# Idle SBUF places lent to a weight stream, and another spread of gate work over the attention chunks

### What is the reference?

```python
h = rms_norm(x, norm_mix_g)
q_n, kc, vc, ksl, vsl, kw, vw, g_n, q_d, k_d, v_d, g_m = split(h @ w_in)
o_nsa = nsa_mixer(q_n, k_cmp, v_cmp, ksl, vsl, kw, vw, sigmoid(g_n))
o_d = rms_norm(diff_mixer(q1, q2, k1, k2, v_d, lam), diff_head_g) * (1 - lam_init)
g_a, g_b = split(sigmoid(g_m))
x = x + (g_a * (o_nsa @ w_up_nsa) + g_b * (o_d @ w_up_diff)) @ w_out
a, b = split(rms_norm(x, norm_ff_g) @ w_ff_in)        # 2 x 5632 columns
x = x + (silu(a) * b) @ w_ff_out
return rms_norm(x, norm_final_g)                       # x is 512 x 2048
```

### Which lines change?

Seven places that lie idle for a time become slots of the stream for that time: both bias tables before they are loaded, the softmax tiles before and after their use, the own input, the place of the split queries, and the roots. A slot now carries the half by which it must be given back, and a unit takes a slot only if it is used up by then (`DONE_AT[u] <= f[2]`); what is loaded or written there afterwards waits for the last such unit (`READ_BY`). The load of the nsa biases and that of the differential biases now wait apart. `NSA_AT` goes from 4 to 2, so the sparse attention runs in chunks 2 to 9 instead of 4 to 11. `FILL` puts 8 halves behind each of the first four chunks, 3 behind the next two, and 2 to 4 behind the others. A tile of probabilities is turned after `min(3, FILL[k])` halves.

```diff
--- before.py
+++ after.py
@@ -63,9 +63,9 @@
 UNITS_OF.update({("FO", n): 22 for n in range(2)})
 HEAVY = ("C", "K", "V")
 
-NSA_AT = 4
-
-FILL = [4] * 14 + [3, 5]
+NSA_AT = 2
+
+FILL = [8] * 4 + [3, 3] + [2] * 5 + [4, 4, 2, 2, 4]
 
 
 def halves_of(block, first=0, last=None):
@@ -159,31 +159,50 @@
 KT_OF = {"UN": NH, "UD": 2 * DH, "FO": FT}
 
 
+
+
+PLACES = {
+    "nsa_bias": (LAST["W1", 0], AT[("V", 0), 5], 1),
+    "diff_bias": (LAST["W1", 0], CHUNK_AT[9], 1),
+    "softmax": (AT[("K", 0), 2], CHUNK_AT[NSA_AT - 1], 1),
+    "quarter0": (CHUNK_AT[DH], HALVES, 2),
+    "quarter1": (CHUNK_AT[2 * DH], HALVES, 2),
+    "quarter2": (CHUNK_AT[3 * DH], HALVES, 2),
+    "after_nsa": (CHUNK_AT[NSA_AT + TILES], HALVES, 3),
+    "after_diff": (FIRST["PX", 0], HALVES, 1),
+    "own": (FIRST["PX", 0], LAST["UD", 1], 1),
+    "splits": (FIRST["PX", 0], FIRST["UD", 0], 1),
+    "softmax_2": (FIRST["PX", 0], LAST["FA", 0], 1),
+    "roots": (FIRST["PX", 0], HALVES, 1),
+    "after_vd": (LAST["VD", 1], HALVES, 2),
+}
+PLACE_OF = [name for name, (_place, _until, count) in PLACES.items() for _ in range(count)]
 FREE_AT = {}
 
 
 def slots():
 
-    free = [(-1, n) for n in range(BASE_SLOTS)]
-    n = BASE_SLOTS
-    after_quarter = [CHUNK_AT[DH * (f + 1)] for f in range(3)]
-    for place, count in [(q, 2) for q in after_quarter] + [(CHUNK_AT[NSA_AT + TILES], 3), (FIRST["PX", 0], 1), (LAST["VD", 1], 2)]:
-        free += [(place, n + i) for i in range(count)]
-        FREE_AT.update({n + i: place for i in range(count)})
-        n += count
+    free = [(-1, n, HALVES) for n in range(BASE_SLOTS)]
+    for i, name in enumerate(PLACE_OF):
+        place, until, _count = PLACES[name]
+        free.append((place, BASE_SLOTS + i, until))
+        FREE_AT[BASE_SLOTS + i] = place
     of, before = [], []
     held = {}
     for u in range(UNITS):
-        free.sort()
-        _place, slot = free.pop(0)
+        chosen = min(f for f in free if DONE_AT[u] <= f[2])
+        free.remove(chosen)
+        slot = chosen[1]
         of.append(slot)
         before.append(held.get(slot))
         held[slot] = u
-        free.append((DONE_AT[u], slot))
-    return of, before, n
+        free.append((DONE_AT[u], slot, chosen[2]))
+    return of, before, BASE_SLOTS + len(PLACE_OF)
 
 
 SLOT, BEFORE, SLOTS = slots()
+
+READ_BY = {name: max([DONE_AT[u] for u in range(UNITS) if SLOT[u] == BASE_SLOTS + i] + [PLACES[name][0]]) for i, name in enumerate(PLACE_OF)}
 USE = [SLOT[:u].count(SLOT[u]) + 1 for u in range(UNITS)]
 
 
@@ -279,8 +298,8 @@
         put(act, n, "u_hi", k)
         put(dve, n, "u_lo", k)
         if 0 <= u < TILES:
-            put(pe, n + 3, "p_turn", u)
-            put(act, n + 3, "p_turn", u)
+            put(pe, n + min(3, FILL[k]), "p_turn", u)
+            put(act, n + min(3, FILL[k]), "p_turn", u)
     end = CHUNK_AT[-1]
     put(pe, end + 2, "d_scores", CHUNKS - 1)
     for d in range(DH):
@@ -385,7 +404,6 @@
         u_hi = [at(f"u_hi{n}", [P, COLS], R_HI + 4 * KB + 2 * KB * n, F32R) for n in range(2)]
         u_lo = [at(f"u_lo{n}", [P, COLS], R_HI + 8 * KB + 2 * KB * n, F32R) for n in range(2)]
         o_d = at("o_d", [P, 2 * DH, OWN], R_HI)
-        m_t = at("m_t", [P, KT, OWN], R_HI + 4 * KB)
         x2 = at("x2", [P, 2, COLS], R_HI + 8 * KB)
 
         oh = at("oh", [BUCKETS + 1, 2 * BROW], R_Z)
@@ -395,15 +413,8 @@
         z = [at(f"z{n}", [P, S], R_Z + 2 * KB * n) for n in range(2)]
         p = [at(f"p{n}", [P, S], R_Z + 4 * KB + 2 * KB * n) for n in range(2)]
         pt = [at(f"pt{n}", [P, NT, P], R_Z + 8 * KB + 2 * KB * n) for n in range(2)]
+        m_t = at("m_t", [P, KT, OWN], R_Z + 8 * KB)
         f_t = at("f_t", [P, FT, OWN], R_Z)
-
-        places = [R_RING + 8 * KB * n for n in range(BASE_SLOTS)]
-
-        places += [place for f in range(3) for place in (R_H + 8 * KB * f, R_H + 32 * KB + 8 * KB * (f + 1))]
-        places += [R_A + 8 * KB * n for n in range(4)]
-        places += [R_H + 24 * KB + 8 * KB * n for n in range(2)]
-        raw = [at(f"raw{n}", [P, UNIT], place) for n, place in enumerate(places)]
-        w_lo = [at(f"w_lo{n}", [P, UNIT], place, F32R) for n, place in enumerate(places[:BASE_SLOTS])]
 
         top = [R_OWN]
 
@@ -435,11 +446,12 @@
         roots = small("roots", [P, S])
         w2 = small("w2", [P, 2, 2, HD])
         wg = small("wg", [P, KT, GN])
+        hid = small("hid", [P, 2, 2 * NB])
+        assert top[0] - c_place >= 8 * KB
         cst = small("cst", [P, 2, P])
         ident, twice = cst[:, 0, :], cst[:, 1, :]
         ones = small("ones", [P, P])
         cols = small("cols", [P, NCOLS])
-        hid = small("hid", [P, 2, 2 * NB])
         kc_t = small("kc_t", [P, NB])
         vc_n = small("vc_n", [NC_, NG, HD])
         pct = small("pct", [NC_, P])
@@ -475,6 +487,16 @@
         cl1 = small("cl1", [P, PAIRS])
         cl2 = small("cl2", [P, PAIRS])
         assert top[0] <= nc.sbuf_usable_end, (top[0], nc.sbuf_usable_end)
+
+        places = [R_RING + 8 * KB * n for n in range(BASE_SLOTS)]
+
+        places += [R_A + 16 * KB, R_A + 24 * KB, R_Z]
+        places += [place for f in range(3) for place in (R_H + 8 * KB * f, R_H + 32 * KB + 8 * KB * (f + 1))]
+        places += [R_A + 8 * KB * n for n in range(4)]
+        places += [R_OWN, R_HI + 4 * KB, R_Z, c_place]
+        places += [R_H + 24 * KB + 8 * KB * n for n in range(2)]
+        raw = [at(f"raw{n}", [P, UNIT], place) for n, place in enumerate(places)]
+        w_lo = [at(f"w_lo{n}", [P, UNIT], place, F32R) for n, place in enumerate(places)]
 
         def bank(name):
             return ctx.enter_context(nc.psum_tensor(name, [P, 512], F32))
@@ -565,14 +587,24 @@
             def slot_free(u):
                 if BEFORE[u] is not None:
                     sp.wait_ge(half_done, DONE_AT[BEFORE[u]] + 1)
-                elif SLOT[u] >= BASE_SLOTS + 10:
+                    return
+                name = PLACE_OF[SLOT[u] - BASE_SLOTS] if SLOT[u] >= BASE_SLOTS else None
+                if name in ("nsa_bias", "diff_bias"):
+                    sp.wait_ge(half_done, LAST["W1", 0] + 1)
+                elif name == "softmax":
+                    sp.wait_ge(blk_ready, 12)
+                elif name in ("quarter0", "quarter1", "quarter2"):
+                    sp.wait_ge(d_chunk_done, DH * (int(name[-1]) + 1))
+                elif name == "after_nsa":
+                    sp.wait_ge(pv_done, TILES)
+                elif name == "after_diff":
+                    sp.wait_ge(d_z_ready, DH)
+                elif name in ("own", "splits"):
+                    sp.wait_ge(d_chunk_done, CHUNKS)
+                elif name in ("softmax_2", "roots"):
+                    sp.wait_ge(a_done, DH)
+                elif name == "after_vd":
                     sp.wait_ge(half_done, LAST["VD", 1] + 1)
-                elif SLOT[u] == BASE_SLOTS + 9:
-                    sp.wait_ge(d_z_ready, DH)
-                elif SLOT[u] >= BASE_SLOTS + 6:
-                    sp.wait_ge(pv_done, TILES)
-                elif SLOT[u] >= BASE_SLOTS:
-                    sp.wait_ge(d_chunk_done, DH * ((SLOT[u] - BASE_SLOTS) // 2 + 1))
 
             def unit(u):
                 slot_free(u)
@@ -620,20 +652,21 @@
             pool.dma_start(bias_d, brow[:, :]).then_inc(brow_stored, 16)
             pool.wait_ge(brow_stored, 16)
 
-            pool.wait_ge(half_done, LAST["W1", 0] + 1)
+            pool.wait_ge(half_done, READ_BY["nsa_bias"] + 1)
             w = 2 * BROW
             sides = [slice(side * OWN, (side + 1) * OWN) for side in range(2)]
             for side, rows in enumerate(sides):
                 pool.dma_start(bias[rows, 0:PAIRS, :],
                                bass.AP(bias_d.tensor, side * w, [[1, OWN], [2 * w, PAIRS], [1, S]])).then_inc(bias_landed, 16)
             pool.dma_start(cbias[:, :, :], bass.AP(bias_d.tensor, BROW, [[CS, NC_], [w, NH], [1, OWN]])).then_inc(bias_landed, 16)
+            pool.wait_ge(half_done, READ_BY["diff_bias"] + 1)
             for rows in sides:
                 pool.dma_start(bias[rows, PAIRS:PAIRS + DH, :],
                                bass.AP(bias_d.tensor, NH * w, [[1, OWN], [w, DH], [1, S]])).then_inc(d_bias_landed, 16)
 
-            pool.wait_ge(d_chunk_done, CHUNKS)
+            pool.wait_ge(half_done, READ_BY["splits"] + 1)
             pool.dma_start(x2[:, :, :], own_pairs).then_inc(x2_landed, 16)
-            pool.wait_ge(half_done, LAST["G", 3] + 1)
+            pool.wait_ge(half_done, READ_BY["own"] + 1)
             for side, rows in enumerate(sides):
                 pool.dma_start(fin_gain[rows, :, :], bass.AP(final_gain.tensor, side * COLS, [[0, OWN], [2 * COLS, 2], [1, COLS]]))\
                     .then_inc(fin_landed, 16)
@@ -1109,6 +1142,8 @@
                     .then_inc(piece_free[BANK[b, 0]], 1)
 
             def fb_step(n):
+                if n == 0:
+                    act.wait_ge(half_done, READ_BY["softmax_2"] + 1)
```

(3 more changed lines are left out.)

### What did one profiled run look like?

One profiled execution on the slowest core, in us unless ns is written; L12 is line 12 of the kernel. 1 busy time (PEld: TensorE's weight loads), 2 busy tenths in 40 slices (PEclk: granted clock), 3 DMA queues, 4 the chain that ended last, 5 costly groups with the idle time before them and its releaser, 6 DMA issues.

```text
span 884.9 us, 7772 instructions; the slowest of 8 cores (873.3 to 884.9 us)
## 1 busy us (share of the span) xinstructions
PE 718.1 (81%) x3398; PEld 350.9 (40%) x3398; DVE 133.8 (15%) x238; ACT 120.1 (14%) x199; POOL 8.4 (1%) x18
## 2 busy tenths in 40 slices
PE   6999998999999999999997566666666666666666
PEld 5786674666455555576331111111112122111111
DVE  3866112111022222411100000000000000000001
ACT  3732111101132223202100000000000000001000
POOL 1000010000000000000000000000000000000000
PEclk8999999999999999999999999999999999999999
DMA  8937999988899899999999999999999999999994
GB/s 246 336 120 239 283 297 260 306 283 310 259 340 328 280 310 279 339 328 337 341 340 327 332 339 344 327 342 338 342 334 335 343 338 338 326 343 341 340 326 173
DMA packets 39569, 274.07 MB, mean 310 GB/s; under 512 B 4643, under 2 KB 4643, under 8 KB 7408
## 3 DMA queue, kind: packets, MB, share of 16 engines
q1 hardware_dynamic: 38304, 269.56, 91.4%
q0 software_dynamic: 1232, 4.01, 1.7%
HBM read 272.98 MB, written 0.58 MB: 309 GB/s over the span
## 4 chain that ended last, share of the span: by engine, by line
PE 49%; DMA 48%; DVE 1%; issue 1%; SPq 0%; ACT 0%; DVEq 0%; ACTq 0%
DMA raw<-in_stream 47%; PE ob L714 17%; PE acc L665 14%; PE acc L862 5%; PE acc L757 3%; PE acc L771 2%; PE ob L729 2%; PE ob L744 2%; DMA x_t<-in_x_turned 1%; PE misc L915 1%; PE ob L849 1%; PE tw L886 1%; PE tw L901 0%; PE tw L826 0%; PE tw L874 0%
## 5 line engine op out<-in xcount | busy, mean ns | idle before, releaser
L714 PE MATMUL ob<-raw,h_t 128*64 128x512 f32 (+1 forms) x768 | 174.7, 580 | 99.2 <-DMA raw<-in_stream 98.5
L714 PEld LDWEIGHTS ob<-raw,h_t 128*64 128x64 f32 x768 | 49.3, 138 | 220.0 <-DMA raw<-in_stream 144.9
L714 PE MATMUL ob<-raw,f_t 128*64 128x512 f32 x352 | 86.9, 615 | 47.5 <-DMA raw<-in_stream 46.3
L714 PE MATMUL ob<-raw,x_own 128*64 128x512 f32 x384 | 88.8, 600 | 0.0
L714 PEld LDWEIGHTS ob<-raw,f_t 128*64 128x64 f32 x352 | 21.9, 138 | 111.6 <-DMA raw<-in_stream 83.0
L665 PE MATMUL acc<-h_hi,w_lo 128*128 128x512 f32 x128 | 52.0, 407 | 6.9 <-DVE h_lo L1172 6.9
L665 PE MATMUL acc<-h_lo,w_hi 128*128 128x512 f32 x128 | 50.9, 397 | 0.0
L665 PE MATMUL acc<-h_hi,w_hi 128*128 128x512 f32 x128 | 50.8, 397 | 0.0
L1391 DVE SCALAR_TENSOR_TENSOR tw_in<-ob,ff_rstd,silu 128x512 f32<-128x512 f32 (+1 forms) x6 | 4.2, 706 | 266.0 <-PE ob L714 266.0
L714 PEld LDWEIGHTS ob<-raw,x_own 128*64 128x64 f32 x384 | 25.0, 136 | 43.7 <-issue 43.6
L1165 DVE TENSOR_TENSOR w_lo<-raw,w_hi 128x1024 fp32r<-128x1024 f32 x24 | 28.7, 1221 | 79.5 <-ACT w_hi L954 79.4
(11 more groups left out here) (186 smaller groups left out, 566.7 us busy)
## 6 DMA issues: line engine op xcount, KB each, us to landing
raw<-in_stream SPq DMA_DIRECT2D x248, 1024.0 KB, 32.5
raw<-in_stream SPq DMA_DIRECT2D x8, 512.0 KB, 24.3
x_t<-in_x_turned SPq DMA_DIRECT2D x3, 1024.0 KB, 17.9
bias<-bias_d POOLq DMA_DIRECT2D x4, 512.0 KB, 21.2
x_t<-in_x_turned SPq DMA_DIRECT2D x2, 256.0 KB, 9.9
x_t<-in_x_turned SPq DMA_DIRECT2D x1, 512.0 KB, 11.4
x_own<-in_own_turned SPq DMA_DIRECT2D x1, 512.0 KB, 26.0
x<-in_own_pairs POOLq DMA_DIRECT2D x1, 512.0 KB, 10.5
```

The source lines that it names most:

```text
L714: t = mm(bank[side * OWN:(side + 1) * OWN, 0:wid], left, w[:, c:c + wid], start=kt == 0, stop=kt == KT_OF.get(b[0], KT) - 1)
```

### How fast was the old version?

| | before |
|---|---|
| time, median of 3 runs | 889.0 us |
| the profiled execution | 886.67 us, span 884.9 us |
| spans of the 8 cores | 873.3 to 884.9 us |
| TensorE busy | 718.1 us (81%) |
| VectorE, ScalarE busy | 133.8 us, 120.1 us |
| moved by the queues | 274.07 MB, mean 310 GB/s |
| chain that ended last | PE 49%, DMA 48% |

### What happened to the run time?

Run time went down by 1.2%.

| | before | after |
|---|---|---|
| time, median | 889.46 us | 878.18 us |
| the profiled execution | 886.67 us, span 884.9 us | 876.23 us, span 874.4 us |
| spans of the 8 cores | 873.3 to 884.9 us | 868.8 to 874.4 us |
| TensorE busy | 718.1 us | 712.0 us |
| mean rate of the queues | 310 GB/s | 313 GB/s |

The ratio is 0.9878, 95% interval 0.9856 to 0.9900: 11.3 us less. Executions in which one die fell to a lower clock are left out everywhere; where only one or two others remain, their times are given and no interval.

A forecast was written before the change was run, and what follows sets the result against it. The prediction took the weight stream to bound the end from 467 us, with late idle queues deciding its start. Order 5 plus bias stall 5 minus softmax 1.5 gave 8.5 us off 889.0: 880.5 us, range 870 to 890.

The forecast's parts named there:

- the new order of work: Eight gate halves behind each of the first four chunks release slots earlier: 1.7 units more loaded, 5 us gained.
- the stall behind the bias load: Behind the K weights, 120:160: 6.7 us lost with slower matmuls; later, split loads and lent slots regain 5 us.
- less cover for softmax: Behind the attention chunks, two halves instead of four give softmax less cover: 1 to 2 us lost.
- The four late slots: Last lent slots (own input, splits, roots) come when the queues are full anyway and give nothing.
- the price of a unit: In the last stage, from 467 us, transfers follow one another at 338 GB/s; a 1 MB unit costs 3.1 us.
- The way to the other side: Eight-half groups outrun the stream during the bias load: 4 us stall, about 1 us per short chunk; 894 us; slower 0.09.

### Why the prediction had nearly the right total and two wrong steps

The forecast was 880.5 us, 8.5 us less than before; measured were 878.18 us, 11.3 us less (ratio 0.9878, interval 0.9856 to 0.9900). It was the sum of 5 us for the new order of work, 5 us for the stall behind the bias load, and 1.5 us lost to less cover for softmax. The four late slots were booked at nothing, but they were in the change all the same. Without them the change is worth 0.38% (3.4 us of 889.46) and not 8.5 us, so that the total came out so near is in part luck.

**The main cause.** The kernel ends in a long stage in which the weight stream alone sets the pace, at 338 GB/s before and after. That stage starts earlier by what the queues load ahead, and what they load ahead is set at the last point at which they were idle because no slot was free. In the kernel before, that was at 280 to 360 us. The change leaves no such gap after about 224 us: idle time of the queues between 240 and 440 us falls from 9.0 to 0.5 us, mean of the 8 cores. By 440 us the queues have moved 132.6 MB instead of 129.0 MB, which is 10.6 us at 338 GB/s. Without the late slots they moved 130.6 MB, and without the early slots and the later bias loads 130.7 MB, against 133.0 MB for the whole change on the same chip. At 338 GB/s that is 7.2 and 6.7 us; the times differ by 6.0 and 6.7 us. No single part does it. The new order alone took 0.25% more time than the kernel before, the later bias loads alone 0.42% less, the whole change 1.2% less.

**What held the kernel, and the price of a unit: right.** The prediction read the end as a chain of transfers of 3.1 us for each MB, with TensorE busy for only 51.73 of 80 us. After the change the same stretch has a share of 1.00 and 338 GB/s again. The Trainium skill, in "DMA: Bandwidth & Descriptors", section "Specifications", puts the limit of HBM for one core at about 358 GB/s; this trace stays 6% below it with the queues full, and the measured rate is the one to use.

**The stall behind the bias load: right in kind, a little low in size.** The stall was put at 6.7 us, of which 5 were to come back because the bias loads moved and early slots were lent. Together they gave 6.7 us (877.8 us without both, 871.2 with both). Both are needed. With the loads moved and no slot lent 3.9 us were gained over the kernel before, and TensorE stalled anew behind the new place: 17.30 of 20 us busy in 180:200 on one core. With the early slots as well no stall is left there (20.00 of 20 us busy on every core). TensorE reached the first attention chunk 6.2 us earlier on the slowest core, 4.6 us in the mean of the 8 cores.

**The order gives 5 us and needs no other part: wrong.** The step counted how far the queues run ahead at one place, the chunk before the attention's end releases its slots. Other places bind once that one is eased. With the order alone the idle time in 240:360 fell only from 8.8 to 5.8 us, and 7.2 us of new idle time appeared at 360 to 440 us, where the kernel before had 0.2 us. The time rose to 882.3 us beside 879.2. On top of all the slots the order may well be worth the 5 us: with all slots and the old order the queues were still idle for 8.9 us in 240:360 (mean of four cores), and its one time was 873.81 us beside 879.2 (ratio 0.994, against 0.9883 with the order).

**The late slots give nothing: wrong, and the main step that failed.** The reason given was that the queues are full when these four places (own input, split queries, softmax tiles, roots) become slots. That was read from a trace of the old order. Under the new order the slots run out in the `PX` and `VD` halves, which follow the attention chunks: TensorE works 40.00 of 40 us there, and the queues wait for it. The plans in the kernels agree. Before the last `VD` half 95 units are used up and 16 slots exist, so that no more than 111 units can be loaded, under the old order as under the new one. A stream that was held up earlier meets this limit less; one that runs ahead stops at it. The late slots raise it to 114. Taking the four late slots out of the kernel after cost 6.0 us (877.2 beside 871.2 us), with a share of 0.81 instead of 1.00 in 380:420 on the same core. Order and late slots together, with the bias loads at their old place and no early slot, gave 3.1 us (ratio 0.9957), close to the 3.5 us that the forecast had left for the order less the loss in softmax.

**Less cover for softmax costs 1 to 2 us: not seen in the time.** From the first chunk's start to the end of the last chunk's scores the kernel before took 221.32 to 371.26 us, 149.9 us, and the kernel after 215.12 to 365.84 us, 150.7 us, 0.8 us longer. Behind it, with 4 halves behind the last chunk instead of 5, TensorE is busy for 38.10 instead of 38.96 us in 360:400, another 0.9 us. So TensorE lost about what was forecast. But the queues are full from 280 to 400 us (shares of 1.00 and 1.01), and no run changed this part alone, so what it cost of the kernel's time is not shown.

**The way to the other side: did not happen, but its mechanism exists.** The strongest rival, 894 us, had the groups of eight halves outrun the stream, with a stall of 4 us and about 1 us more in each short chunk. Such groups do outrun the stream: with the order alone TensorE was busy for 37.77 of 40 us in 220:260, about 1.5 us lost beyond the wait of 0.7 us at the first chunk that the kernel before has too. In the kernel after it is busy for 39.30 of 40 us in 200:240 and for all of 240:280.

**What stays open.** What the order adds to all the slots rests on one time; what the early slots add (some 4 us) rests on two. Why the gap at 216:224 is deeper than before was not tried. The planner lets a unit use a lent place only if it is used up before the place must be given back. In its plan the softmax place holds no unit after half 87, the last before the first chunk, so at most seven slots are in use there; with the old order it is eight. That this makes the gap is an inference.

### What carries over to other kernels?

Where one stage is bound by the stream and an earlier one by compute, list every place at which the queues go idle for want of a slot, and after easing one, look for the next: the last such place sets the start of the stream-bound stage. Never call a buffer worthless because the queues were full there in the old schedule; count units used up plus slots at each place under the new one. A transfer of another queue that stalls the stream needs either another time or more slots in front of it, and here the stall went only with both.

### What did the runs show of the hardware?

The bias loads cost more than their bytes. In the kernel before, in the stretch behind their issue, and in the kernel after, behind the issue of each pair:

```profile
129.00:150.00 21.00, 19.64 (x93) 11.91 (x91) 3.37 (x6) 1.51 (x2) 3.06 (x5) 1.00 0.96 263
```

```profile
164.00:179.00 15.00, 15.00 (x70) 10.38 (x68) 2.96 (x3) 2.70 (x3) 1.85 (x3) 1.00 1.01 280
281.00:295.00 14.00, 14.00 (x75) 7.93 (x72) 2.96 (x11) 4.58 (x11) 1.24 (x2) 1.00 1.00 272
```

The queues are busy for 0.96 to 1.01 of the time and move 263 to 280 GB/s, where the stream alone moves 338 at the same share. So a full share is not a full rate: 21 us at 263 instead of 338 GB/s is 4.7 us of transfer lost, on top of the time for the 2 MB of the tables themselves. With the bias loads moved away from there, the queues of the same core moved 274 GB/s in 120:160 at a share of only 0.84; with them there it was 267 GB/s at 0.96. That the small pieces of these loads are the reason is an inference; no run changed them.
